# New turn lists for four engines in the mixing stages of a hybrid decoder trunk

## The diff under test

The four lists that set the order of turns in the mixing stages are replaced by others. Every name occurs as often as before in each list; no instruction, tile, buffer or semaphore is changed. The whole diff:

```diff
--- before.py
+++ after.py
@@ -173,35 +173,35 @@
 LO_POOL = (1, 3, 5)
 SUM_BANKS, RS_BANK = (0, 1, 2), 3
 PE_TURNS = """
-    in in in in in in in in prep in in in in in in in prep in in in prep in in in in in inv2 inv1 inv0 in in inv2 in
-    prep inv2 inv0 inv1 in in inv1 inv0 inv2 prep inv1 in inv0 inv2 in inv1 inv0 cb2 cb2 sS sS sS inv0 in inv0 in
-    inv0 inv1 sS inv0 dt tok2 inv1 inv0 tok2 inv1 in inv0 dt in in in tok2 in in inv1 rw2 in in rw2 inv1 in in inv1
-    nS in cb0 nS rw2 in nS rw2 in rw2 in mb0 cb0 cb0 in tok0 in tok0 mb0 in in rt0 rw2 mb0 rt0 in in mb0 in mb0 tok0
-    in rw0 mb1 rw0 in in rw0 rw0 mb1 rw0 mb1 rt0 rw0 mb1 rw0 rw0 cb1 rw0 mb1 cb1 cb1 rw0 tok1 mb2 tok1 tok1 rw0 rt0
-    rt0 rw1 mb2 rt0 rw1 mb2 rw1 rw1 rt1 mb2 rt1 rw1 rt1 rt1 rw1 rt1 mb2 rt1 rw1 rw1 rw1 rt2 rw1 rt2 rw1 rt2 out out
+    in in in in in in in in prep in in in in in in in prep in in in prep in in in in in in inv2 inv1 inv0 in in prep
+    inv2 inv1 in in inv2 inv0 inv2 inv1 inv0 inv1 inv0 prep in in inv0 inv1 in sS inv0 inv2 sS inv0 sS inv0 in cb2
+    sS cb2 inv1 dt tok2 inv0 inv1 tok2 inv0 tok2 in in in in dt rw2 inv1 in rw2 inv1 inv0 in in in in in inv1 nS rw2
+    cb0 in in nS inv1 rw2 in rw2 nS cb0 in mb0 cb0 in in tok0 tok0 rw2 mb0 in mb0 in rt0 tok0 in rt0 in mb0 in mb0
+    in rw0 mb1 in in rw0 mb1 rw0 rw0 mb1 rw0 rt0 rw0 mb1 rw0 rw0 cb1 cb1 rw0 rt0 mb1 cb1 rt0 rw0 tok1 tok1 mb2 tok1
+    rw0 mb2 rw1 mb2 rt0 rw1 rw1 rt1 mb2 rw1 rt1 rw1 rt1 mb2 rt1 rt1 rw1 rt1 rw1 rw1 rw1 rt2 out rw1 rt2 rw1 rt2 out
     rt2 out rt2 rt2
 """
 ACT_TURNS = """
-    dt in in in in prep prep in in in in prep prep in in prep in in prep in in prep prep in in in in in in in in
-    in in in in prep conv in in prep conv prep in in conv in in sS dt dt tok2 conv tok2 dt in in in in conv tok2
-    in conv in conv in rw2 in in in in in rw2 rw2 in in mb0 mb0 tok0 in in tok0 mb0 in in rt0 in mb0 mb0 tok0 in
-    mb1 rw0 mb1 in mb0 rw2 mb1 rt0 rt0 rw0 mb1 rw0 rw0 mb1 rw0 mb1 tok1 mb2 tok1 tok1 mb2 rt0 rw0 mb2 rw1 rt0
-    mb2 rt1 rt1 rt1 rw1 rt1 mb2 mb2 rt1 out out rw1 rw1 rw1 rt2 rw1 rt2 rt2 rt2 rt2
+    in in in in prep in in prep in prep prep in in in prep in in prep in in in prep prep in in in in in in in in dt
+    in in in in in prep in prep conv in in in conv sS dt dt tok2 tok2 in in prep tok2 in conv in dt rw2 conv conv in
+    in in in in in in conv in rw2 in rw2 in mb0 conv in in tok0 mb0 mb0 in in in tok0 mb0 mb0 rt0 tok0 in mb1 mb1
+    rw0 rw2 mb1 in mb0 rw0 rt0 mb1 rt0 rw0 rw0 mb1 rw0 out tok1 rt0 mb1 tok1 mb2 tok1 mb2 mb2 rw1 rw0 rt0 rt1 mb2
+    rt1 rt1 rt1 mb2 rw1 rw1 mb2 rw1 rt1 rw1 rt2 rt2 rw1 rt2 rt2 out rt2
 """
 DVE_TURNS = """
-    prep in in in in in in in prep in in in in in in prep in in in prep in prep prep in prep prep in inv2 inv1 in
-    inv0 inv1 in inv1 inv0 inv2 inv0 inv2 in inv2 in prep inv0 inv1 inv2 in inv2 inv2 inv0 inv1 conv conv conv conv
-    inv1 inv1 in conv conv inv0 inv0 inv2 conv conv inv1 inv0 inv2 in conv inv0 inv0 conv conv conv cb2 cb2 inv1
-    inv1 inv0 inv0 inv0 inv0 in inv1 conv conv dt conv conv inv0 inv0 dt inv1 inv1 dt dt dt dt dt dt inv0 inv1 dt dt
-    dt inv0 dt dt in conv conv conv conv in conv conv conv conv in conv conv inv1 inv1 conv conv rw2 in xs inv1 inv1
-    in xs nS nS rot xs nS cb0 nS rw2 in nS nS rw2 in cb0 cb0 mb0 in rot rot mb0 rt0 rt0 in in in in rw2 mb0 rw2 mb0
-    rw2 mb0 mb0 mb0 mb0 mb0 mb0 rw0 mb1 rw0 mb0 rw2 mb1 rw0 mb1 mb1 mb1 mb1 mb1 mb1 rw0 cb1 cb1 cb1 mb1 mb1 rw0 mb1
-    mb2 rw0 rt0 rw0 rw0 rt0 rw0 rw1 mb2 rt0 rt0 mb2 mb2 rt0 rw1 rt1 rt1 mb2 mb2 mb2 rw1 rt1 rt1 mb2 mb2 rt1 rt1 rw1
-    mb2 rt1 out out rt2 rt2 rw1 rw1 rw1 rw1 rw1 rt2 rt2 rt2 rt2 rt2 rt2
+    prep in in in in in in in in prep in in in in in prep in in in prep in prep prep in in prep prep in inv2 in inv2
+    inv1 inv0 inv2 inv0 prep inv1 in inv0 in inv1 inv0 inv2 inv1 inv1 inv2 conv conv conv in inv2 inv2 inv0 conv
+    conv inv1 inv1 conv inv0 inv0 conv inv2 inv0 conv inv1 in conv inv0 inv0 conv conv inv0 in inv1 inv1 inv2 inv0
+    inv0 inv0 cb2 conv cb2 conv inv1 conv dt conv inv0 inv0 in dt inv1 inv1 dt conv dt dt dt dt dt inv0 dt dt dt
+    conv dt conv inv1 rw2 conv conv conv dt conv in in in conv conv conv conv inv0 inv1 inv1 xs conv conv inv1 in nS
+    rw2 in nS xs in inv1 xs nS cb0 rot nS nS nS cb0 rw2 mb0 cb0 in rot rot mb0 rt0 mb0 rt0 rw2 rw2 mb0 in mb0 mb0
+    mb0 mb0 mb0 mb0 in rw2 rw0 mb1 mb1 rw0 mb1 mb1 rw0 mb1 mb1 mb1 rw0 mb0 cb1 mb1 rw2 cb1 cb1 mb1 mb1 rw0 mb1 mb2
+    rw0 rt0 rw0 rt0 rw1 rw0 mb2 mb2 rt0 mb2 rt0 rw1 rt1 rt1 mb2 mb2 mb2 rw1 rt1 rt0 rt1 mb2 mb2 rt1 out rw1 rt1 mb2
+    rw0 rt2 rt2 rw1 rw1 rw1 rw1 rt2 rw1 rt2 rt1 rt2 rt2 rt2 out rt2 in in in
 """
 POOL_TURNS = """
-    prep prep shift conv conv prep conv conv conv conv xv conv conv rot xv xv xv xv mb0 rot mb1 mb2 rt1 conv mb1 rt2
-    mb2 mb2 rt2
+    prep prep conv conv conv prep xv conv conv conv xv conv xv rot conv xv rot mb0 xv mb1 mb2 rt2 mb2 shift rt2 rt1
+    conv mb2 mb1
 """
```

## The computation

```python
def trunk(x, ...):
    for i in range(DEPTH):                      # DEPTH = 2, D_MODEL = 1024
        h = rmsnorm(x, W['norm_mix'][i])
        cp = h @ W['w_in'][i]                   # one projection for all three groups
        ca = cp[..., :COLS_A]
        cb = cp[..., COLS_A:COLS_A + COLS_B]
        cc = cp[..., COLS_A + COLS_B:]
        ya, sh, Sa = rwkv7_mixer(ca, s_shift[i], s_rwkv[i], ...)
        yb, Sb = retention_mixer(cb, s_ret[i], pos0, W['ret_norm'][i])
        yc, cv, hc = mamba2_mixer(cc, s_conv[i], s_ssm[i], ...)
        x = x + jnp.concatenate([ya, yb, yc], axis=-1) @ W['w_out'][i]
        h = rmsnorm(x, W['norm_ffn'][i])
        if i % 2 == 0:
            x = x + swiglu(h, ...)
        else:
            x = x + moe_swiglu(h, ...)          # top 2 of 8 experts

def rwkv7_recurrence(r, decay, k, v, kk, a, S0):
    def step(S, inp):
        r_t, w_t, k_t, v_t, kk_t, a_t = inp
        sa = jnp.einsum('bhvk,bhk->bhv', S, -kk_t)
        S = (S * w_t[:, :, None, :] + sa[..., None] * (kk_t * a_t)[:, :, None, :]
             + v_t[..., None] * k_t[:, :, None, :])
        return S, jnp.einsum('bhvk,bhk->bhv', S, r_t)
```

## Baseline

| | |
|---|---|
| median of 3 runs (lowest, highest) | 1288.29 us (1285.4, 1288.77) |
| profiled execution: time, span | 1286.09 us, 1284.2 us |
| mean granted clock of TensorE | 0.969 |
| TensorE matmul busy | 1219.2 us (95%), 10029 instructions |
| VectorE busy | 930.0 us (72%) |
| ScalarE busy | 715.2 us (56%) |
| GpSimd busy | 133.6 us (10%) |
| chain of waits, share of the span | TensorE 78%, VectorE 13%, ScalarE 4%, issue 4% |

### Its profile

One profiled execution on the slowest core, in us unless ns is written; L12 is line 12 of the kernel. 1 busy time (PEld: TensorE's weight loads), 2 busy tenths in 40 slices (PEclk: granted clock), 3 DMA queues, 4 the chain that ended last, 5 costly groups with the idle time before them and its releaser, 6 DMA issues.

```text
span 1284.2 us, 26017 instructions
## 1 busy us (share of the span) xinstructions
PE 1219.2 (95%) x10029; PEld 1087.6 (85%) x10029; DVE 930.0 (72%) x1477; ACT 715.2 (56%) x1109; POOL 133.6 (10%) x161
## 2 busy tenths in 40 slices
PE   7989999899999999998999989899999999999996
PEld 6978788799999999997888878887888888788785
DVE  7586855666555557857775576588989989998996
ACT  6633355235433334573435534587878878777784
POOL 1031310210000000102131011001010110101010
PEclk9999999689999999999999988999999999999998
DMA  7321420255445444242232116389979979997992
GB/s 294 122 84 47 124 93 34 77 197 187 149 151 169 151 148 132 68 136 74 61 110 107 35 35 228 115 301 339 343 251 357 329 256 346 320 356 254 360 323 96
DMA packets 63832, 236.29 MB, mean 184 GB/s; under 512 B 7537, under 2 KB 7761, under 8 KB 63089
## 3 DMA queue, kind: packets, MB, share of 16 engines
q1 hardware_dynamic: 60960, 221.51, 49.7%
q0 software_dynamic: 2336, 12.81, 2.7%
q10 hardware_dynamic: 432, 0.52, 0.1%
HBM read 225.41 MB, written 8.09 MB: 182 GB/s over the span
## 4 chain that ended last, share of the span: by engine, by line
PE 78%; DVE 13%; ACT 4%; issue 4%; DMA 0%; DVEq 0%; ACTq 0%
PE bank L619 12%; PE bank L621 11%; PE bank L620 11%; PE bank L1399 8%; PE bank L1376 6%; PE bank L1378 6%; PE bank L1377 6%; PE bank L613 3%; DVE wlo L1971 3%; ACT whi L1462 2%; PE bank L1296 2%; DVE cvx L2100 1%; PE bank L929 1%; PE bank L1341 1%; PE bank L1060 1%
## 5 line engine op out<-in xcount | busy, mean ns | idle before, releaser
L1971 DVE TENSOR_TENSOR wlo<-wraw,whi 128x1024 fp32r<-128x1024 f32 x407 | 502.2, 1247 | 166.9 <-ACT whi L1462 159.9
L1462 ACT ACTIVATE whi<-wraw 128x1024 fp32r<-128x1024 f32 x407 | 428.8, 1059 | 348.1 <-PE bank L621 285.8
L619 PE MATMUL bank<-hh,whi 128*128 128x320 f32 x576 | 189.2, 329 | 14.2 <-DVE Dx L2085 7.7
L620 PE MATMUL bank<-hl,whi 128*128 128x320 f32 x576 | 180.6, 313 | 0.0
L621 PE MATMUL bank<-hh,wlo 128*128 128x320 f32 x576 | 180.6, 313 | 0.0
L1376 PE MATMUL bank<-whi,hh 128*128 128x512 f32 (+1 forms) x384 | 147.4, 384 | 3.4 <-DVE wlo L1971 3.0
L1378 PE MATMUL bank<-wlo,hh 128*128 128x512 f32 (+1 forms) x384 | 143.6, 374 | 0.0
L1377 PE MATMUL bank<-whi,hl 128*128 128x512 f32 (+1 forms) x384 | 143.2, 373 | 0.0
L619 PEld LDWEIGHTS bank<-hh,whi 128*128 128x128 f32 x576 | 110.4, 192 | 26.0 <-DVE Dx L2085 9.6
L619 PE MATMUL bank<-rawh,whi 128*128 128x320 f32 x384 | 120.3, 313 | 0.5 <-DVE rawl L2531 0.3
L620 PE MATMUL bank<-rawl,whi 128*128 128x320 f32 x384 | 119.5, 311 | 0.0
(11 more groups left out here) (426 smaller groups left out, 2067.4 us busy)
## 6 DMA issues: line engine op xcount, KB each, us to landing
wraw<-in_w SPq DMA_DIRECT2D x410, 512.0 KB, 5.0
smb<-in_s_ssm POOLq DMA_DIRECT2D x2, 1536.0 KB, 7.5
out_o_ssm<-smb POOLq DMA_DIRECT2D x2, 1536.0 KB, 7.2
cst<-in_consts SPq DMA_DIRECT2D x1, 2097.0 KB, 13.3
srw<-in_s_rwkv POOLq DMA_DIRECT2D x2, 768.0 KB, 6.3
out_o_rwkv<-srw POOLq DMA_DIRECT2D x2, 768.0 KB, 3.6
x<-in_x SPq DMA_DIRECT2D x2, 640.0 KB, 5.0
cBs<-cB SPq DMA_DIRECT2D x16, 80.0 KB, 2.1
```

Of the source, the lines that this page charges most:

```text
L619: mm(out, hi, rh, start=first, stop=False)
L620: mm(out, hi, rl, start=False, stop=False)
L1462: af(whi[:, ring % HI, :], wraw[:, POS[ring], :], ACT.Copy).then_inc(S("slot_hi"), 1)
L1971: tt(wlo[:, POS[ring], :], wraw[:, POS[ring], :], whi[:, ring % HI, :].bitcast(F32), ALU.subtract).then_inc(S("slot_split"), 1)
```

## On the chip

The edit saved 1.0% of the run time.

With the new lists the kernel takes 1274.05 us (median of 4 runs, 1273.57 to 1274.98) against 1288.36 us (4 runs, 1285.40 to 1288.77) for the lists of before: a ratio of 0.9895, 95% interval 0.9878 to 0.9912, so 14.3 us or 1.1% faster. The profiled execution took 1274.12 us with a span of 1272.3 us; that of before took 1286.09 us (span 1284.2 us), so the two profiles lie 11.9 us apart.

A forecast was written before the change was run, and what follows sets the result against it. The prediction took TensorE as the bound in both mixing stages, so only its idle time and granted clock could move. It summed 1288.3 - 6 + 4 = 1286.3, rounded to 1286.5 us, range 1277 to 1297 us.

The forecast's parts named there:

- The step that failed first: Tails of both mixing stages, short products at a clock down to 0.71: order nearly kept, so no term in the sum.
- The saving that was forecast, minus 6 us: Before the first inversion, TensorE's 3.07 us wait for a token-shift result: about 3 us saved in each of two layers.
- The cost that was forecast, plus 4 us: Inversions called closer together, with no projection turn between: about 2 us more waiting per layer.
- the prediction's way to the other side: Packed inversions lower the clock mid-stage: 3 to 4 us per layer, about 1295 us; slower by over 0.3% had chance 0.34.

## Review

### Why the prediction was wrong

The prediction was 1286.5 us (1277 to 1297 us), about 2 us less than before; the kernel took 1274.05 us, 14.3 us less than before and 3 us below the range.

**The main cause.** The gain lies in the tails of the two mixing stages, the 70 to 81 us of each from the start of the last tile of the input projection on, where TensorE has mostly short products left, through the first three tiles of the output projection; what lies ahead of that in a stage is its front. The new order made the tails 16.6 us shorter, and 13.3 us of that is busy time of TensorE for the same products, executed at a granted clock of 0.88 and 0.95 in place of 0.81 and 0.83; 3.3 us is idle time (11.9 to 8.6 us). That it is the tail's order was shown by exchange: the new tail order on the old front took 1270.95 us against 1288.33 us, and the old tail order on the new front 1301.86 us. The mean granted clock of the whole span, over all runs, went the same way: 0.965 to 0.971 with the old lists, 0.977 to 0.979 with the new ones, 0.978 to 0.983 with the new tail alone, and 0.960 to 0.965 with the old tail on the new front.

**That the clock is a cost of its own here** was shown by adding 12 needless products of 128x128 by 128 columns per layer to the tails of the old kernel. Ahead of TensorE's waits they raised the tails' clock to 0.89 and took the kernel from 1287.84 to 1280.22 us, although they are more work; one turn later, behind the waits, they raised the clock as much, and the products of before took 12.7 us less, but the time stayed at 1287.08 us (1287.18 us before): the added products took 7.7 us, and the idle time grew by 4.6 us. Reading the tails of all runs together gives the rate. (Us, the two layers summed; "below full clock" is the length times one less the clock.)

| kernel | length | TensorE busy | idle | below full clock |
|---|---|---|---|---|
| old lists | 161.3 | 149.4 | 11.9 | 29.0 |
| new lists | 144.7 | 136.1 | 8.6 | 12.4 |
| old front, new tail | 144.2 | 133.4 | 10.8 | 10.1 |
| new front, old tail | 169.9 | 154.2 | 15.7 | 32.3 |
| two weight copies earlier | 157.9 | 148.0 | 9.9 | 26.8 |
| new order in the late part only | 157.6 | 145.2 | 12.3 | 23.6 |
| new order in the first part only | 158.9 | 148.5 | 10.4 | 27.0 |
| products added ahead of waits (7.5 us) | 154.3 | 145.5 | 8.8 | 17.0 |
| products added behind waits (7.7 us) | 160.9 | 144.5 | 16.5 | 17.7 |

Between the old and the new lists, busy time fell by 13.3 us while the time below full clock fell by 16.6 us: about 0.8 us for each. At that rate all rows without added work have a common remainder of 126 us of busy time, within 2.4 us (the new front with the old tail is farthest off, at 128.4 us); the two with added work, less that work, have 124.4 and 122.6 us, and against the old lists each us below full clock was worth 0.95 and 1.1 us there. In the tails the length is so nearly the work at full clock, plus 0.8 of the time below full clock, plus the idle time. Each row is one profile.

**The step that failed first.** The prediction held that the tails of both stages keep nearly the same order, and so they stand at nothing in its sum; they became 16.6 us shorter. The last names of the lists are alike. Ahead of them, TensorE's turns were reordered (RWKV's, retention's and Mamba's against one another), the first turn of the output projection came ahead of four others, and on ScalarE the two weight copies for the output projection, which stood as a pair ahead of the copy that TensorE waited 2.9 us for, were set apart. Moving that pair alone in the old kernel gave 1282.17 us against 1288.33 us (3.6 to 7.5 us less by the interval), with the wait 1.9 us shorter in each layer. The row that should have stopped the argument was there: 32 us at a clock of 0.71 in the tail of layer 0, which the prediction priced at 9 us and then used only as a danger for the middle of the stage. The place with the largest loss was held to be fixed.

**The saving that was forecast, minus 6 us.** The prediction expected about 3 us per layer from a token-shift result that VectorE now makes earlier. The mechanism happened: the wait of 3.07 us for it became 0.88 us. Its size was off, since 1.3 us of waits of the same kind appeared earlier in the stage, so that all of that kind went from 3.9 us to 2.2 us in each layer: 1.7 us and not 3 us. And between 128 and 150 us a wait of 1.6 us for a weight half was new.

**The cost that was forecast, plus 4 us.** The prediction expected about 2 us more per layer of waits at inversions that are called closer together. Its direction was right. TensorE's waits for VectorE's results of the inversions went from 4.4 us in the first layer (2.2, 1.3 and 0.9 us) to 5.8 us (1.2, 1.8 and 2.8 us), so 1.4 us more, and the clock in the 32 us from 96 us fell from 0.95 to 0.84. That fall was the prediction's way to the other side, priced at 3 to 4 us per layer; its terms give 1292 to 1294 us, not the 1295 us that it states. In all the fronts became 3.5 and 2.6 us longer in the two profiles, and 1.8 and 1.7 us by the means of all profiles, where the sum had them 1 us shorter each. Put alone, that part of the change would probably have made the kernel slower: the new tail on the old front was 3.1 us faster than the whole change by the medians, though the two intervals touch.

**What stays open.** Which feature of the new tail keeps the clock up. With either half of the tail in the new order and the other in the old, the kernel took 1283.66 and 1285.61 us (1287.84 us before), 6.4 us together in place of 17.4 us, and the joints brought waits of up to 2.5 us of their own. The orders of TensorE, ScalarE and VectorE were always exchanged together, so which engine's order does it is open too. It isn't the idle time as such: with products added behind the waits the idle time rose to 16.5 us and the clock rose too. What about the added products lifts it, their size or their number, wasn't varied. The first products of the output projection, which use the whole array and 320 columns, come 48 and 45 us into the tail in the new order and 60 us in the old one; that fits the runs with added products, but it wasn't tried by itself, and it can't be all. In the first 45 us of the tail, which hold no product of the output projection in either order, the clock was already 0.92 and 1.00 with the new lists and 0.89 in both layers with the old ones.

### What to carry to other kernels

When a list of turns changes, compare the lists stretch by stretch, and first in the stretch where the granted clock is lowest, because there a reordering can be worth more than the waits it removes: here 13 us of 17 us. Price a low clock as a cost of its own (here 0.8 to 1.1 us of busy time for each us below full clock, in the kernels whose clock rose most), beside the idle time. Where an engine does work ahead of time, such as weight copies, put it in a gap of that engine, not right ahead of a result that the bounding engine waits for.

### What the runs showed of the hardware

TensorE's clock fell while it was hardly idle. In the tail of layer 0 of the kernel before, in slices of 8 us:

```profile
218.00:226.00 8.00, 7.19 (x123) 6.20 (x121) 6.07 (x22) 3.67 (x8) 0.94 (x2) 0.85 0.01 2
226.00:234.00 8.00, 8.00 (x184) 7.27 (x182) 5.61 (x17) 1.26 (x3) 0.00 (x0) 0.79 0.01 2
234.00:242.00 8.00, 7.25 (x114) 5.98 (x114) 5.84 (x18) 2.64 (x8) 1.65 (x3) 0.78 0.13 47
242.00:250.00 8.00, 5.50 (x30) 3.79 (x32) 4.10 (x10) 3.84 (x7) 0.32 (x1) 0.65 0.01 2
250.00:258.00 8.00, 8.00 (x94) 6.97 (x91) 4.05 (x8) 1.37 (x4) 7.50 (x6) 0.50 0.75 263
```

From 226 to 234 us it was busy throughout, with 184 products, most of them of 64 rows or of 8 columns, and the clock was 0.79; from 250 to 258 us it was busy throughout at 0.50, the 1.2 GHz level. The output projection's products do not end that at once. They start at 254.3 us, and where they stand back to back they follow one another every 0.27 us up to 264.5 us, and every 0.15 us from 265 us on. In layer 1 of the kernel after, a slice of the same kind of work with more idle time ran at full clock:

```profile
732.00:740.00 8.00, 6.39 (x117) 5.47 (x118) 5.69 (x20) 4.76 (x11) 1.13 (x2) 1.00 0.01 2
```

So the busy share of a slice doesn't tell its clock. The Trainium skill says, in "TensorE: Matmul & The Clock Gate", section "What's actually happening", that the array is throttled by default and that activity releases it. The runs with needless products agree in direction (0.81 and 0.83 became 0.89), and the slices above show that a TensorE that counts as busy in the profile can still be at the lower level.

The same lists can meet the clock differently in the two layers: the tail of the kernel after took 74.04 us at 0.88 in layer 0 and 70.61 us at 0.95 in layer 1, with idle times of 4.2 and 4.4 us. The whole difference is busy time, 69.81 against 66.26 us, for the same products.
